# Eight-core encoder trunk on Trainium2: separate orders for ScalarE and VectorE, more slots for split weights, four plain f32 units

## The diff under test

ScalarE and VectorE each get a list of their own, `ACT_ORDER` and `DVE_ORDER`, which is derived from the reuse of slots up to the end of layer 0, written out by hand through the attention, and derived again in the second MLP. The split slots become `SLOTS`: besides the 4 + 2 + 3 there are 3 in the buffer of the rest tokens (up to UP 4) and 3 in the buffer of h (up to AK). The output units AO 0 to 3 are not split: TensorE multiplies them in plain f32 against an unsplit `at_full`. The attention's jobs stand in another order, with no runs of ones among them, and PV g now follows PT g. The last retention head's norm is computed ahead of its output jobs, around two halves of the last gate job. Banks are given to jobs by an order of their own. Cut to its core:

```diff
-RAW, WS = 4, 4
+RAW, WS, PLAIN_UNITS, AHEAD = 4, 4, 4, 5
...
+    job(("R", "col", RH - 1))
     gate(RH - 1, 3)
+    job(("R", "row", RH - 1))
     for k in range(KT):
         job(("O", RH - 1, k), ("O", RH - 1, k // 2))
-        if k in (1, 2):
-            job(("R", ("col", "row")[k - 1], RH - 1))
...
-    attn_queries(0)
-    attn_queries(1)
+    job(("AQ", 0), *[("AQ", 0, i) for i in range(4)])
+    job(("QT", 0))
+    job(("AQ", 1), *[("AQ", 1, i) for i in range(4)])
...
-    for half in range(2):
-        job(("XT", half))
-        job(("QT", half))
-    for g in range(3):
-        scores(g)
+    scores(0)
+    job(("XT", 0))
+    job(("QT", 1))
+    scores(1)
+    job(("XT", 1))
+    scores(2)
     turned(0)
+    job(("PV", 0))
     scores(3)
     turned(1)
-    job(("PV", 0))
+    job(("PV", 1))
     turned(2)
-    job(("PV", 1))
+    job(("PV", 2))
     turned(3)
-    job(("PV", 2))
     job(("PV", 3))
...
-FREE_FROM = [None] * WS + [("X", RH - 2, KT - 1)] * WS_BEHIND + [("DOWN", KT - 1)] * LATE_WS
+PLAIN = [U["AO", b] for b in range(PLAIN_UNITS)]
+CUT_NO = [sum(v not in PLAIN for v in range(u + 1)) for u in range(len(UNITS))]
+
+SLOTS = ([("w_cut", i, None, len(UNITS)) for i in range(WS)]
+         + [("behind", i, ("X", RH - 2, KT - 1), len(UNITS)) for i in range(WS_BEHIND)]
+         + [("in_rest", i, ("K", RH - 1, 1, 2), U["UP", 4]) for i in range(3)]
+         + [("in_h", i, ("UP", FB - 1), U["AK", 0]) for i in range(3)]
+         + [("late", i, ("DOWN", KT - 1), len(UNITS)) for i in range(LATE_WS)])
...
+    last_down = UNITS[u] in [("DOWN", KT - 1, q) for q in (1, 2, 3)]
+    fit = [i for i, (kind, _, job, until) in enumerate(SLOTS)
+           if u < until and (job is None or FIRST_JOB[u] > JOB[job]) and (kind == "in_h" or not last_down)]
+    slot = min(fit, key=lambda i: since[i])
...
+          **{("DOWN", KT - 1, q): (("DOWN", KT - 2), False) for q in (1, 2, 3)},
+          ("AQ", 0, 0): (("DOWN", KT - 1), False), ("AQ", 0, 1): (("DOWN", KT - 1), False),
+          ("AQ", 0, 2): (("N2post", "row"), True), ("AQ", 0, 3): (("N2post", "row"), True)}
+LATER = {("X", 0, 0): (("S", 0, 2), True), ("X", 0, 1): (("S", 0, 5), True)}
+EARLY_UNITS = U["AQ", 1, 0]
...
+BEHIND_UP1 = {("UP1", q + 1, AHEAD): q for q in range(3)} | {("D1", AHEAD): 3}
+ACT_ORDER = turns() + [
+    ("N2", "col"), *cuts("AQ", (1, 0), (1, 1)), ("N2", "row"), ("AK", 0), ("AK", 1), *cuts("AQ", (1, 2), (1, 3)),
+    ("QT", 0), ("AV", 0), ("AV", 1), ("AV", 2), *scored(0), ("XT", 0), ("QT", 1), *scored(1), ("XT", 1),
+    *scored(2), *turned(0), ("PV", 0), *cuts("AO", (4,)), *scored(3), *turned(1), ("PV", 1), *cuts("AO", (5,), (6,)),
+    *turned(2), ("PV", 2), *cuts("AO", (7,)), *turned(3), ("PV", 3), *cuts("UP1", (0, 0), (0, 1), (0, 2)),
+    ("AO", 0), ("AO", 1), *cuts("UP1", (0, 3)), ("HT", 0), ("HT", 1)]
+DVE_ORDER = turns(LATER) + [
+    ("N2", "col"), *cuts("AQ", (1, 0), (1, 1)), ("N2", "row"), ("AK", 0), ("AK", 1), ("AQ", 0), *cuts("AQ", (1, 2)),
+    ("QT", 0), *cuts("AQ", (1, 3)), ("AV", 0), ("AV", 1), ("AV", 2), ("AQ", 1), *scored(0), ("QT", 1), *scored(1), ("NORM", 0),
+    *scored(2), *turned(0), ("PV", 0), ("NORM", 1), *scored(3), *turned(1), ("PV", 1),
+    *cuts("AO", (4,)), ("NORM", 2), *cuts("AO", (5,)), ("NORM", 3), *turned(2), *cuts("AO", (6,)), ("PV", 2), *turned(3),
+    *cuts("AO", (7,)), ("PV", 3), *cuts("UP1", (0, 0), (0, 1), (0, 2)), ("AO", 0), ("AO", 1),
+    ("HT", 0), ("HT", 1), *cuts("UP1", (0, 3))]
+AO_BEHIND = {("PV", 1): range(0, 2), ("PV", 2): range(2, 4)}
...
+def last_turns(order):
+
+    first = max(U[name[1:]] for name in order if name[0] == "cut") + 1
+    places = {}
+    for u in range(first, len(UNITS)):
+        v = CUT_BEFORE[u]
+        job = JOBS[FIRST_JOB[v] if v in READ_MIDWAY else LAST_JOB[v]]
+        at = max((JOB[job], v not in READ_MIDWAY), (JOB["UP1", 0, 0], False), *places)
+        if UNITS[u] in BEHIND_UP1:
+            at = max(at, (JOB["UP1", BEHIND_UP1[UNITS[u]], 1], True))
+        places.setdefault(at, []).append(u)
+    for n in range(JOB["UP1", 0, 0], len(JOBS)):
+        order = order + [("cut", *UNITS[u]) for u in places.get((n, False), [])]
+        order = order + [JOBS[n]] + [("cut", *UNITS[u]) for u in places.get((n, True), [])]
+    return order
+
+
+ACT_ORDER, DVE_ORDER = last_turns(ACT_ORDER), last_turns(DVE_ORDER)
...
+                if h == RH - 1:
+                    gate_part(JOB["G", h, 3], 0, KT // 2)
...
+            def gate_part(n, first, end):
+
+                u, = READS[n]
+                if first == 0:
+                    start(n)
+                    unit_ready(u)
+                for k in range(first, end):
+                    mm = mm3(bank(n)[:, 0:WIN], unit(u, part(k)), h_piece(0, k), k == 0, k == KT - 1)
+                return mm
...
+                if half == 0:
+                    m = JOB["AQ", 1]
+                    start(m)
+                    query_units(m, range(2))
+                start(n)
...
+                        if u in PLAIN:
+                            mm = pe.matmul(bank(n + half)[:, :], stat(i), unit(u, part(half, HALF)), start=i == 0,
+                                           stop=i == blocks - 1)
+                        else:
+                            mm = mm3(bank(n + half)[:, :], stat(i), unit(u, part(half, HALF)), i == 0, i == blocks - 1)
...
-                    out_rows(n, range(KT // 2 - 1, KT // 2), AG - 2)
...
+                whole = bank(n)[rows, :].rearrange("p (j t) -> p j t", j=GROUP)
+                if g < 2:
+                    act.activation(at_full[rows, :, :], whole, ACT.Copy).then_inc(evacuated[BANK[n]], 1)
+                else:
...
-                if g and j == (1 if g == 1 else GROUP - 1):
-                    inverse_sums(g - 1)
-
-            def inverse_sums(g):
+
...
+            for name in DVE_ORDER:
+                kind, *i = name
+                if kind == "cut":
+                    unit_rest(U[tuple(i)])
+                else:
+                    run[kind](JOB.get(name), *i)
```

More of the change, by code:

```diff
@@ L186 @@
 TAKEN = list(range(len(JOBS)))
-for name, user in (("N0", ("Q", 0, 0)), ("N1", ("UP", 0)), ("N2", ("AK", 0)), ("R", ("O", RH - 1, 0))):
+for name, user in (("N0", ("Q", 0, 0)), ("N1", ("UP", 0))):
     for form in ("col", "row"):
-        n = JOB[(name, form, RH - 1) if name == "R" else (name, form)]
-        TAKEN.remove(n)
-        TAKEN.insert(TAKEN.index(JOB[user]), n)
+        TAKEN.remove(JOB[name, form])
+        TAKEN.insert(TAKEN.index(JOB[user]), JOB[name, form])
 TAKEN.remove(JOB["Q", 1, 0])
@@ L222, in raw_before @@
     return early_unit(d - LATE_RAW) if d >= LATE_RAW else None
-FREE_FROM = [None] * WS + [("X", RH - 2, KT - 1)] * WS_BEHIND + [("DOWN", KT - 1)] * LATE_WS
+PLAIN = [U["AO", b] for b in range(PLAIN_UNITS)]
[5 more added lines that the diff above has]
+         + [("late", i, ("DOWN", KT - 1), len(UNITS)) for i in range(LATE_WS)])
 CUT_SLOT, CUT_BEFORE = [], []
-users, since = [None] * len(FREE_FROM), [-1 if job is None else JOB[job] + 1 for job in FREE_FROM]
+users, since = [None] * len(SLOTS), [-1 if job is None else JOB[job] + 1 for _, _, job, _ in SLOTS]
 for u in range(len(UNITS)):
-    slot = since.index(min(since))
+    if u in PLAIN:
+        CUT_SLOT.append(None)
+        CUT_BEFORE.append(None)
+        continue
+    last_down = UNITS[u] in [("DOWN", KT - 1, q) for q in (1, 2, 3)]
+    fit = [i for i, (kind, _, job, until) in enumerate(SLOTS)
+           if u < until and (job is None or FIRST_JOB[u] > JOB[job]) and (kind == "in_h" or not last_down)]
+    slot = min(fit, key=lambda i: since[i])
     CUT_SLOT.append(slot)
@@ L240 @@
           ("V", 0, 3): (("V", 0, 1), False),
[5 rows of a table removed]
[L246 to L252, removed]
-          ("N2", "col"): ("AV", 2)}
@@ L254, with cut_places @@
-BANK, BEFORE, last_on = [], [], [[] for _ in range(BANKS)]
-turn = 0
-for n, name in enumerate(JOBS):
[6 rows of a table added]
+          **{("DOWN", KT - 1, q): (("DOWN", KT - 2), False) for q in (1, 2, 3)},
[3 more added lines that the diff above has]
+EARLY_UNITS = U["AQ", 1, 0]
+def cut_places(later={}):
+    places, last = {}, (0, False)
+    for u in range(WS, EARLY_UNITS):
+        v = CUT_BEFORE[u]
+        midway = v in READ_MIDWAY
+        job = JOBS[(FIRST_JOB if midway else LAST_JOB)[v]] if v is not None else SLOTS[CUT_SLOT[u]][2]
+        at_job, after = (CUT_AT | later).get(UNITS[u], (job, not midway))
+        if at_job is not None:
+            last = max(last, (TAKEN.index(JOB[at_job]), after))
+            places.setdefault(last, []).append(u)
+    return places
@@ new lines, in turns, with cuts, scored @@
+def turns(later={}):
+    places, order = cut_places(later), []
+    for at, n in enumerate(TAKEN[:TAKEN.index(JOB["N2post", "row"]) + 1]):
+        order += [("cut", *UNITS[u]) for u in places.get((at, False), []) if UNITS[u] not in INSIDE.values()]
+        order.append(JOBS[n])
```

(135 more changed lines are left out.)

12 lines of the change are left out of this document (6 added, 6 removed), and 11 rows, old and new, of the table CUT_AT.

## The computation

```python
for layer in range(2):
    h = rms_norm(x, g_pre_mix[layer])
    h = retention_mixer(h, ...) if layer == 0 else windowed_gqa_mixer(h, ...)
    x = x + rms_norm(h, g_post_mix[layer])
    h = squared_relu_mlp(rms_norm(x, g_pre_mlp[layer]), w_up[layer], w_down[layer])
    x = x + rms_norm(h, g_post_mlp[layer])

# retention_mixer: q, k, v, g = split(h @ w_in); o = forward + backward decayed (q.k) v, per head;
#                  (silu(g) * rms_normed(o)) @ w_out
# windowed_gqa_mixer: q, k, v = split(h @ w_in); scores with |t-s| <= 128, ALiBi bias and a sink column;
#                  softmax(scores) @ v @ w_out
# squared_relu_mlp: relu(h @ w_up) ** 2 @ w_down
```

## Baseline

| | us |
|---|---|
| three timed runs | 1005.01, 1022.23, 1021.77 (median 1021.77) |
| profiled execution, its own time | 1010.69 |
| profiled execution, span of the slowest core | 1008.9 |
| spans of the 8 cores | 1002.0 to 1008.9 |
| TensorE busy | 978.9 (97%) |
| VectorE busy | 575.5 (57%) |
| ScalarE busy | 480.5 (48%) |
| read from HBM | 137.07 MB |

### One profiled run, no edit

One profiled execution on the slowest core, in us unless ns is written; L12 is line 12 of the kernel. 1 busy time (PEld: TensorE's weight loads), 2 busy tenths in 40 slices (PEclk: granted clock), 3 DMA queues, 4 the chain that ended last, 5 costly groups with the idle time before them and its releaser, 6 DMA issues.

```text
span 1008.9 us, 13467 instructions; the slowest of 8 cores (1002.0 to 1008.9 us)
## 1 busy us (share of the span) xinstructions
PE 978.9 (97%) x5492; PEld 948.8 (94%) x5492; DVE 575.5 (57%) x798; ACT 480.5 (48%) x686; POOL 14.3 (1%) x14
## 2 busy tenths in 40 slices
PE   7999999999999999999989999999999998979997
PEld 7999999999999999999989999999999997768886
DVE  5755454555546555454567555553333377957884
ACT  6744442444524455243343455542222247759873
POOL 0400000000000000000000000000000000000000
PEclk9999999999999999999998999999999999888899
DMA  8424333244232452343411344444444285347992
GB/s 271 147 84 127 110 118 105 63 124 126 85 105 63 126 167 84 105 126 125 125 64 45 122 146 146 144 132 125 127 126 126 79 273 176 103 146 252 343 324 102
DMA packets 37789, 138.47 MB, mean 137 GB/s; under 512 B 4704, under 2 KB 4832, under 8 KB 37216
## 3 DMA queue, kind: packets, MB, share of 16 engines
q1 hardware_dynamic: 37440, 137.06, 43.6%
q10 hardware_dynamic: 288, 0.55, 0.1%
HBM read 137.07 MB, written 0.52 MB: 136 GB/s over the span
## 4 chain that ended last, share of the span: by engine, by line
PE 86%; DVE 6%; DMA 2%; ACT 2%; issue 1%; POOL 1%; SPq 1%; POOLq 0%; DVEq 0%; ACTq 0%
PE bank L615 28%; PE bank L617 28%; PE bank L616 28%; DMA w_raw<-in_w_units 2%; DVE s_t L1516 1%; POOL x_rest_in L554 1%; PE bank L730 1%; DVE w_cut_lo L1273 1%; PE bank L700 1%; PE bank L632 1%; ACT w_cut_hi L1004 1%; POOL x_rest_in L555 0%; DVE s_t L1528 0%; PE bank L967 0%; DVE w_cut_lo L1274 0%
## 5 line engine op out<-in xcount | busy, mean ns | idle before, releaser
L1273 DVE TENSOR_TENSOR w_cut_lo<-w_raw,w_cut_hi 128x1024 fp32r<-128x1024 f32 x141 | 173.3, 1232 | 131.7 <-ACT w_cut_hi L1004 131.5
L1004 ACT ACTIVATE w_cut_hi<-w_raw 128x1024 fp32r<-128x1024 f32 x141 | 147.9, 1051 | 82.7 <-PE bank L617 75.5
L615 PE MATMUL bank<-h_win_hi,w_cut_hi 128*128 128x384 f32 x240 | 83.1, 346 | 1.6 <-DVE h_win_lo L1274 0.9
L616 PE MATMUL bank<-h_win_lo,w_cut_hi 128*128 128x384 f32 x240 | 82.1, 342 | 0.0
L617 PE MATMUL bank<-h_win_hi,w_cut_lo 128*128 128x384 f32 x240 | 82.1, 342 | 0.0
L1273 DVE TENSOR_TENSOR w_cut_behind_lo<-w_raw,w_cut_behind_hi 128x1024 fp32r<-128x1024 f32 x42 | 51.1, 1224 | 48.4 <-ACT w_cut_behind_hi L1004 48.4
L615 PE MATMUL bank<-aT_hi,w_cut_hi 128*128 128x384 f32 x224 | 75.7, 338 | 0.9 <-DVE aT_lo L1273 0.9
L616 PE MATMUL bank<-aT_lo,w_cut_hi 128*128 128x384 f32 x224 | 75.6, 337 | 0.0
L617 PE MATMUL bank<-aT_hi,w_cut_lo 128*128 128x384 f32 x224 | 75.6, 337 | 0.0
L615 PE MATMUL bank<-hT_hi,w_cut_hi 128*128 128x384 f32 x180 | 61.3, 341 | 0.0
L617 PE MATMUL bank<-hT_hi,w_cut_lo 128*128 128x384 f32 x180 | 61.0, 339 | 0.0
(11 more groups left out here) (311 smaller groups left out, 2514.8 us busy)
## 6 DMA issues: line engine op xcount, KB each, us to landing
w_raw<-in_w_units SPq DMA_DIRECT2D x167, 512.0 KB, 4.0
w_late<-in_w_units SPq DMA_DIRECT2D x45, 512.0 KB, 7.7
w_raw<-in_x_units SPq DMA_DIRECT2D x32, 512.0 KB, 3.9
x_rest_in<-in_x_rest SPq DMA_DIRECT2D x2, 1280.0 KB, 13.8
y<-in_x_win SPq DMA_DIRECT2D x4, 384.0 KB, 7.2
dist<-in_dist SPq DMA_DIRECT2D x1, 1536.0 KB, 19.9
x_res<-in_x_win SPq DMA_DIRECT2D x1, 1536.0 KB, 9.2
q_scale<-in_q_scale SPq DMA_DIRECT2D x1, 512.0 KB, 9.8
```

The source lines that it names most:

```text
L615: pe.matmul(dst, stat[0], mov[0], start=first, stop=False)
L616: pe.matmul(dst, stat[0], mov[1], start=False, stop=False)
L1004: act.activation(unit(u, slice(None))[0], raw(u), ACT.Copy, scale=1.0 if scale is None else scale) \
L1273: return dve.tensor_tensor(dst, src, hi.bitcast(f32), ALU.subtract)
```

## On the chip

Change in run time: -0.64%.

| | before | after |
|---|---|---|
| timed executions, lowest | 1005.01 us | 996.80 us |
| profiled execution, its own time | 1010.69 us | 999.98 us |
| profiled execution, spans of the 8 cores | 1002.0 to 1008.9 us | 988.7 to 998.2 us |
| TensorE busy, slowest core | 978.9 us | 963.5 us |
| VectorE busy, slowest core | 575.5 us | 568.6 us |

The ratio of after to before is 0.9936, 95% interval 0.9915 to 0.9957: 0.6% faster, some 6.4 us. This ratio and those of the experiments are taken from executions in which no die of the chip was disturbed (three of after's seven: 996.80, 999.34 and 999.98 us), so the plain medians, 1013.84 and 1006.17 us, are not comparable.

What follows compares the result with a forecast made beforehand. TensorE, busy 97%, was taken as the bound for most of the span, with VectorE waited for in the attention and last head's norm; -5 -5 -2 -3 -1 +2 +1 = -13 us, from 1010.7 to about 997 us, range 984 to 1012.

Steps and rivals of the forecast that it cites:

- Five microseconds at the turned tokens: Attention: VectorE's cuts ahead of the turned tokens move before the output jobs or behind the turn; about 5 of 5.9 us go.
- The second MLP pays 1 us for starting with fewer units in hand: Second MLP's start: three or four split units in hand instead of nine may cost 1 us.
- the way to the other side, 1016 us: Second MLP: busy VectorE and ScalarE starve TensorE of split units, 1.2 us a cut, some 15 units; 1016 us.
- Eight microseconds from query units cut sooner, a score's bank and four cuts fewer (2 + 3 + 3): Attention: earlier query cuts save 2 + 3 us of waits; four cuts off VectorE's chain, 4.5 us, count as 3.
- one from the runs of ones: Attention: runs of ones, 1.50 us each, partly hidden in the same waits, are counted as 1 us saved.
- Four plain units: -3 us in VectorE, +2 us in TensorE: Attention's output units: four cuts fewer on VectorE count 3 us; eight plain f32 matmuls cost TensorE about 2 us more.
- Two microseconds at the head's norm: Last head's norm: computed first, it shrinks the 2.8 us wait for the squares' sum by about 2 us.
- The start of the sum, 1010.7 us: Whole kernel: the savings were subtracted from the 1010.7 us of the profiled execution of before.

## Afterwards

### Why the prediction was right in direction and double in size

The main cause, stated outright: the gain comes from two moves in the order in which ScalarE and VectorE split weight units, and neither kernel that had only one of them kept it. One takes five units of the second MLP out of the way of the turned tokens; the other lets them take up a result of the second MLP that TensorE needs before they split further units of the next quarter. Put into the kernel before, with nothing else, the two give 0.9926 (0.9903 to 0.9949), while the whole change gives 0.9936 (0.9915 to 0.9957). The first alone gives 0.9981 (0.9969 to 0.9993); the whole change without the second gives 0.9983 (0.9963 to 1.0004). The second alone was not put into the kernel before, so that it would do without the first is not excluded. The rest of the change, the attention's new job order, the plain f32 units, the further slots and the early head norm, adds nothing in sum that these runs can tell from zero.

Point by point:

- *Five microseconds at the turned tokens.* Right. VectorE did five cuts of about 1.2 us ahead of the turned tokens' rest, and TensorE waited 5.9 us; after, 0.8 us. TensorE's clock, which stood at 0.50 for some 4.6 us behind that wait, went back to 1.00 there with it: an estimated 2.3 us more (half of 4.6), which the prediction did not count.
- *The second MLP pays 1 us for starting with fewer units in hand; if it starves, the gain is lost (the way to the other side, 1016 us).* The danger was real and of another kind. With the cuts moved and nothing else, TensorE waited 3.8 to 5.2 us at one place on every core, some 55 us into the second MLP, and most of the gain was given back. It did not lack a unit: ScalarE, which takes its list in order, split eight units around one turned result, each 1.06 us long and the last ones behind a transfer that had yet to land, before it took up a result of the last quarter, 5.9 to 7.8 us after TensorE had finished that. The rule by which unit 5 of the next quarter, and with it the units that follow in the list, is split behind both results of the present one removes that wait: the row of eight splits is still there, but of units three places earlier, and the result is taken up after 1.7 to 2.9 us; the prediction did not name the rule. Without it the change's second MLP took 100.5 us (six cores at full clock) instead of 94.1. The Trainium skill says on "Trainium Architecture — The Big Picture" (Inside one NeuronCore) that each engine has its own instruction stream and meets the others at semaphores only; the trace agrees, and shows the price: ScalarE stood idle 0.55, 0.18 and 0.66 us for landings with TensorE's result lying ready, 1.4 us of TensorE's wait of 5.2.
- *Eight microseconds from query units cut sooner, a score's bank and four cuts fewer (2 + 3 + 3), and one from the runs of ones.* This is the step that failed in size. The two waits named fell, from 2.1 to 0.9 us and from 3.0 to 0. But all waits of TensorE between the first matmul of the keys and the last output product grew, from 5.9 to 10.3 us (means of the 8 cores). In the new order each product with v follows the turn of its own probabilities, and TensorE waits for their rest in VectorE four times, 5.8 us on core 5, then 1.6 us for `atT_lo`, 1.0 for the normalised scores and 0.9 for `at_full`. What did go are the runs of ones, 7.5 us of TensorE's time in that stretch, of which the prediction counted 1; waits took more than half of their place. The scores began 8.0 us sooner after AK than before (32.6 us instead of 40.6), 4.6 of it the runs of ones and only 0.8 the waits; the stretch from the first score to the last output product grew by 6.7 us, from 42.1 to 48.8. Putting these products a group apart only moved the wait to the normalised scores (5.9 us) and shortened the attention by 0.8 us: the chain of scores, exponentials, normalisation and turns seems to set it. In all the attention is 6.5 us shorter (86.2 instead of 92.7), and with the five late cuts alone, runs of ones and old job order kept, it is already 6.0 us shorter.
- *Four plain units: -3 us in VectorE, +2 us in TensorE.* The price was right: a product of 512 columns takes 0.92 us (eight matmul records, four products, in 3.67 us, the line below) against 0.70. What it buys depends on the order around it. In the new attention, giving the four cuts back costs 0.5%, and 5.9 us of attention in the profiles, where 3 were counted; in the old one, where they stand ahead of the scores in one row, the kernel with the two moves does as well without plain units.
- *Two microseconds at the head's norm.* Too much: the wait for the squares' sum fell from 2.8 to 1.9 us. Layer 0 is 1.2 us shorter in the profiles (808.3 instead of 809.5), but kernels with the same layer 0 as before took 807.7 to 809.5 us, so nothing more than the wait's 0.9 us shows.
- *The start of the sum, 1010.7 us.* It was 4.9 us above 1005.8 us, the middle of the timed executions of before that the ratio rests on. The profiled execution of before ran the first half of its second MLP at a granted clock of 0.84, the kernel after at 1.00. A part of that came with the wait for the turned tokens, but two stretches of 15 us at 0.81 on cores 0 to 3, and longer ones on the others, did not: that execution's mean clock was 0.972, against 0.982 in 33 timed ones. So a gain of twice the true size, 13 instead of 6.4 us, led by luck to 997 us, close to the 996.8 to 1000.0 us measured: two errors cancelled. The prediction took the time of one profiled execution as that of the kernel.

Core 5 of after, TensorE's timeline at the plain units (start us, us, what; two matmul records for one product):

```profile
865.92 3.67 PE L1026 MATMUL bank<-w_raw,at_full 128*128 128x512 f32 x8 [0.89 <-ACT at_full L1299]
```

One thing fits and was not isolated: a slower TensorE hides the wait in the second MLP. The profiled execution of before, at 0.84 there, has no such wait; nor, beyond 0.2 us, have cores 2 and 3 in the change without the rule, which ran the stage at 0.81 (0.969 and 0.971 over the span), while cores 0, 1 and 4, at 0.989 and more, waited 4.6 to 5.1 us. So the late wait seems to cost most where the clock is full, and a profile taken at a lower clock may not show it.

### What to carry to other kernels

Look for work that an engine does ahead for later stages in front of a result that another engine is about to wait for, at every place where it is put. Moving it behind that result paid here at the turned tokens and in the second MLP, but not everywhere: the splits that stood in a row ahead of the scores, moved to places among them, made the attention 8.9 us longer. When a wait is removed and the time doesn't follow, compare stage lengths core by core: here a new wait stood 55 us further on. And when the profiled execution lies some us off the timed ones, compare granted clocks before it is used as the base of a sum.

### What the runs showed of the hardware

- In the second MLP, with all 8 cores loading, the DMA share stands at 0.88 to 1.01 and the rate at 290 to 337 GB/s on each core over 60 us (905 to 965 us, in before, after, the change without the rule and before with the two moves); units of 512 KB then come every 1.6 to 1.8 us, more slowly than TensorE uses them at full clock (six matmuls of 0.23 us, 1.4 us). The Trainium skill, "DMA: Bandwidth & Descriptors" (Specifications), gives about 358 GB/s as what one core gets from HBM; these rates lie up to 20% below it and so agree.
- Some cores ran at a mean granted clock of 0.81 for the whole second MLP while others were at 1.00 in the same execution: 0.81 is between the two levels of 1.2 and 2.4 GHz. It showed on neighbouring pairs (cores 4 and 5 of the kernel with its products apart, whose last matmul ended at 998.5 us, against 983 to 992 us on the other six).
- A single wait of 4.9 us, with TensorE fully busy at 1.00 ahead of it, was followed by a stretch at a mean clock of 0.66 (10 us), of which 6.6 us were at 0.50, the lower level of 1.2 GHz: matmuls of 512 columns that start every 0.43 us instead of 0.23 us, as they also do at the start of the second MLP in the profile before.
